# Feed-forward stage as seven half-size block products per matrix, three pairs of 348 tokens

**Profiler page.** One profiled execution on the slowest core, in us unless ns is written; L12 is line 12 of the kernel. 1 busy time (PEld: TensorE's weight loads), 2 busy tenths in 40 slices (PEclk: granted clock), 3 DMA queues, 4 the chain that ended last, 5 costly groups with the idle time before them and its releaser, 6 DMA issues.

```text
span 2862.0 us, 50826 instructions
## 1 busy us (share of the span) xinstructions
PE 2720.5 (95%) x17652; PEld 2587.4 (90%) x17652; DVE 1259.9 (44%) x2438; ACT 926.4 (32%) x1969; POOL 1350.5 (47%) x1844
## 2 busy tenths in 40 slices
PE   5899999996999999997999999999999999999995
PEld 4799999995888888885999999999999999999995
DVE  7643330016666667675551166215621463136302
ACT  4322241123444444442322222222222222222221
POOL 4311113122555555552655556555555555555553
PEclk9899999995999999998999999999999999999998
DMA  5332233234344344333344444443444444444432
GB/s 199 111 105 79 72 84 93 79 96 121 100 114 114 113 113 113 110 107 118 125 132 128 129 128 128 141 131 115 141 140 130 124 140 132 126 135 134 123 113 74
DMA packets 225945, 336.76 MB, mean 118 GB/s; under 512 B 78426, under 2 KB 161562, under 8 KB 223018
## 3 DMA queue, kind: packets, MB, share of 16 engines
q1 hardware_dynamic: 206266, 333.15, 38.0%
q10 hardware_dynamic: 19584, 2.36, 0.5%
HBM read 265.67 MB, written 69.78 MB: 117 GB/s over the span
## 4 chain that ended last, share of the span: by engine, by line
PE 81%; DVE 3%; ACT 1%; issue 1%; DMA 0%; ACTq 0%; SPq 0%; DVEq 0%
PE a_fr L134 9%; PE a_inv L134 9%; PE a_inv L132 8%; PE a_fr L132 8%; PE a_inv L133 8%; PE a_fr L133 8%; PE a_wide_prod_pair L132 3%; PE a_wide_one_one L132 3%; PE a_wide_one_one L134 2%; PE a_wide_one_one L133 2%; PE a_wide_prod_pair L134 2%; PE a_wide_prod_pair L1651 2%; PE a_wide_prod_pair L133 2%; PE a_wide_one_one L1613 1%; PE a_fr L1528 1%; PE a_wide_one_one L1575 1%
## 5 line engine op out<-in xcount | busy, mean ns | idle before, releaser
L940 POOL TENSOR_TENSOR c_w_lo<-c_raw,c_w_hi 128x512 fp32r<-128x512 f32 x640 | 851.2, 1330 | 631.8 <-ACT c_w_hi L963 631.7
L963 ACT ACTIVATE c_w_hi<-c_raw 128x512 fp32r<-128x512 f32 x640 | 405.0, 633 | 1052.0 <-PE a_fr L134 516.2
L134 PE MATMUL a_fr<-c_mid_hi,c_w_lo 128*128 128x416 f32 x1280 | 451.8, 353 | 0.0
L134 PE MATMUL a_inv<-c_h_hi,c_w_lo 128*128 128x416 f32 x1280 | 451.6, 353 | 0.0
L132 PE MATMUL a_inv<-c_h_hi,c_w_hi 128*128 128x416 f32 x1280 | 450.0, 352 | 0.0
L132 PE MATMUL a_fr<-c_mid_hi,c_w_hi 128*128 128x416 f32 x1280 | 448.3, 350 | 0.0
L133 PE MATMUL a_inv<-c_h_lo,c_w_hi 128*128 128x416 f32 x1280 | 447.0, 349 | 0.0
L133 PE MATMUL a_fr<-c_mid_lo,c_w_hi 128*128 128x416 f32 x1280 | 446.7, 349 | 0.0
L1079 DVE COPY c_out<-a_fr 128x416 f32 x40 | 23.7, 592 | 627.3 <-PE a_fr L134 627.3
L2336 POOL TENSOR_TENSOR b_lane_t<-b_lane_a,b_lane_n 128x60 f32<-128x60 f32 (+24 forms) x558 | 161.6, 290 | 190.7 <-DMA b_lane_a<-scratch_at_lanes 148.4
L133 PEld LDWEIGHTS a_fr<-c_mid_lo,c_w_hi 128*128 128x128 f32 x1280 | 240.5, 188 | 4.0
(11 more groups left out here) (275 smaller groups left out, 4612.8 us busy)
## 6 DMA issues: line engine op xcount, KB each, us to landing
c_raw<-in_w_ff SPq DMA_DIRECT2D x320, 512.0 KB, 3.6
scratch_proj<-a_row SPq DMA_DIRECT2D x22, 1152.0 KB
b_qkv<-scratch_proj SPq DMA_DIRECT2D x18, 768.0 KB, 6.0
a_raw<-in_w_in SPq DMA_DIRECT2D x23, 512.0 KB
a_x<-in_x SPq DMA_DIRECT2D x18, 512.0 KB, 3.6
scratch_h_rows<-a_h SPq DMA_DIRECT2D x18, 512.0 KB
b_lane_a<-scratch_at_lanes SPq DMA_DIRECT2D x72, 128.0 KB, 2.7
b_res<-scratch_h_rows SPq DMA_DIRECT2D x18, 512.0 KB, 3.3
```

The costliest lines, as they stand in the source:

```text
L134: return pe.matmul(out, w_lo, x_hi, start=False, stop=last)
L940: pool.tensor_tensor(w_lo[:, p % 2, ks, :], raw[:, p, ks, :], w_hi[:, p % 2, ks, :].bitcast(F32), ALU.subtract).then_inc(w_lo_done, 1)
L963: act.activation(w_hi[:, p % 2, ks, :], raw[:, p, ks, :], ACT.Copy).then_inc(w_hi_done, 1)
```

**Starting point.**

| what | before |
|---|---|
| median time | 2,863.65 us |
| profiled execution (span) | 2,862.0 us |
| TensorE (PE) busy | 2,720.5 us, 95% |
| VectorE (DVE) busy | 1,259.9 us, 44% |
| ScalarE (ACT) busy | 926.4 us, 32% |
| GpSimd (POOL) busy | 1,350.5 us, 47% |
| mean granted TensorE clock | 0.974 of full speed |
| DMA traffic | 336.76 MB, mean 118 GB/s |

**Reference program.**

```python
def post_sublayers(h, mix, w_o, ln1_g, ln1_b, w_ff1, w_ff2, ln2_g, ln2_b):
    h = layer_norm(DEEP_ALPHA * h + mix @ w_o, ln1_g, ln1_b)
    f = jnp.square(jax.nn.relu(h @ w_ff1)) @ w_ff2
    return layer_norm(DEEP_ALPHA * h + f, ln2_g, ln2_b)
```

**Patch.** Each of the two matrices is cut in halves along both of its sides, and the tokens are taken as three pairs of two times 348 (2,088 rows, the last 8 beyond the real ones). A product of two-by-two blocks is then made with seven half-size block products in place of eight, on sums and differences of blocks: the operand quarters are changed in place by VectorE, the products are added up from PSUM by VectorE or copied by ScalarE. Four of the seven products need sums or differences of weight quarters. These are made in the first pair, from a unit and a second unit loaded beside it, and stored in a new DRAM scratch tensor, from which the other two pairs load them. The low parts of the weights are now made by VectorE, and relu and square by ScalarE. The residual rows come in tiles of 116, six per pair. All loops of the stage are written out in full. Around it, some stores of the mixing stage are issued behind the first loads of the feed-forward stage, and the last transposes of the mixing stage are placed behind later rows of matmuls.

```diff
-BLOCK = 416
-BLOCKS = OUT_ROWS // BLOCK
-LN_TILE = BLOCK // 4
+PAIRS, HALF_TOK = 3, 348
+TOK = HALF_TOK // 3
...
+    QUAD = FT // 2
+    KQ, OQ = KT // 2, KT // 2
+    TICKS = QUAD
+    UP, DOWN = 0, 1
+    PRODUCTS = range(7)
+    PHASE = len(PRODUCTS) * TICKS
+    UNITS_M = TICKS // 2
     BUFFERS = 4
-    mid_hi, mid_lo = m.sb("mid_hi", [P, FT, BLOCK], F32R), m.sb("mid_lo", [P, FT, BLOCK], F32R)
-    w_lo = m.sb("w_lo", [P, 2, KT, P], F32R)
-    gain, shift = m.sb("gain", [TOK, D_MODEL]), m.sb("shift", [TOK, D_MODEL])
-    x, y = m.sb("x", [TOK, 2, D_MODEL]), m.sb("y", [TOK, D_MODEL])
-    h_lo = m.sb("h_lo", [P, KT, BLOCK], F32R)
-    ident, eps, spare = m.sb("ident", [P, P]), m.sb("eps", [P, 1]), m.sb("spare", [P, 8])
-    stats, mean_var = m.sb("stats", [TOK, LN_TILES, 2, 6]), m.sb("mean_var", [TOK, LN_TILES, 2])
-    small = m.sb("small", [TOK, LN_TILES, 2])
-    n = Memory(nc, ctx, "c", 150528)
-    out = n.sb("out", [P, KT, BLOCK])
-    piece = n.sb("piece", [P, 2, BLOCK])
+    TILES_N = 2 * HALF_TOK // TOK
...
+    COPIES, ADDITIONS = (0, 2), (1, 3, 4, 5, 6)
+    FINALS = (1, 4, 5, 6)
+    COMBINED = (3, 4)
+    SUMMED = (2, 3, 4, 6)
+    CHANGED = (2, 3, 4, 5)
+    LAST = PAIRS - 1
+    LN_AT = {0: (0, 6), 1: (1, 4), 2: (2, 1), 3: (2, 9), 4: (5, 4), 5: (6, 3)}
+    TAIL_AT = {0: 5, 1: 9, 2: 13}
...
+    def operand(phase, i, k):
+        j, t = ((0, 0), (1, 0), (0, 1), (0, 1), (0, 0), (1, 0), (1, 1))[i]
+        return quarter(phase, k, j, t)
+    def result(phase, o, j, t):
+        if phase == UP:
+            return mid[:, j * QUAD + o, t, :]
+        return out[:, j * OQ + o, t * HALF_TOK:(t + 1) * HALF_TOK]
+    def bank(b, phase, i, r):
+        if phase == UP:
+            late = b == LAST and i == 6 and r >= TICKS - 4
+            return (second_banks if late else first_banks)[r % 4]
+        return (first_banks if (i + (b < LAST)) % 2 == 0 else second_banks)[r]
...
+        def load(number):
+            b, phase, i, u = unit_of(number)
+            p = number % BUFFERS
+            if number >= BUFFERS:
+                sp.wait_ge(w_lo_done, 2 * (number - BUFFERS) + 2)
+            if stores_before(number):
+                sp.wait_ge(sum_out[p], 16 * stores_before(number))
+            if is_summed(number):
+                first = {2: io["w_ff"][phase, 2, u], 3: io["w_sum"][phase, 0, u], 4: io["w_ff"][phase, 0, u],
+                         6: io["w_ff"][phase, 1, u]}[i]
+                second = {2: io["w_ff"][phase, 3, u], 3: io["w_ff"][phase, 0, u], 4: io["w_ff"][phase, 2, u],
+                          6: io["w_sum"][phase, 1, u]}[i]
+                sp.dma_start(raw[:, p, :, :], first).then_inc(raw_in[p], 16)
+                s = sum_number(number)
+                if s >= 2:
+                    sp.wait_ge(summed, s - 1)
+                sp.dma_start(x[:, s % 2, :, :], second).then_inc(x_in[s % 2], 16)
+            else:
+                sp.dma_start(raw[:, p, :, :], source(phase, i, u)).then_inc(raw_in[p], 16)
+        def store_sum(number):
+            b, phase, i, u = unit_of(number)
+            sp.wait_ge(summed, sum_number(number) + 1)
+            sp.dma_start(io["w_sum"][phase, SUMMED.index(i), u], raw[:, number % BUFFERS, :, :]).then_inc(sum_out[number % BUFFERS], 16)
...
-        def unit(n, place, psum, src_hi, src_lo, start, stop, arriving=False):
+        def up_row(b, i, r):
+            half = tick(b, UP, i, r)
+            pe.wait_ge(w_lo_done, half + 1)
+            bank_free(b, UP, i, r)
+            for k in range(KQ):
+                if r == 0:
+                    pe.wait_ge(t_lo_done, t_by(b, UP, i, k))
+                slot, at = t_slot(b, UP, i, k), r % 2 * KQ + k
+                last = three_products(pe, bank(b, UP, i, r)[:, 0:HALF_TOK], w_hi[:, half // 2 % 2, at, :], w_lo[:, half // 2 % 2, at, :],
+                                      t_hi[:, slot, :], t_lo[:, slot, :], k == 0, k == KQ - 1)
+            last.then_inc(rows_done, 1)
+        def down_row(b, i, r):
+            half = tick(b, DOWN, i, r)
+            pe.wait_ge(w_lo_done, half + 1)
+            pe.wait_ge(t_lo_done, t_by(b, DOWN, i, r))
+            slot = t_slot(b, DOWN, i, r)
+            for o in range(OQ):
+                if r == 0:
+                    bank_free(b, DOWN, i, o)
+                at = r % 2 * OQ + o
+                last = three_products(pe, bank(b, DOWN, i, o)[:, 0:HALF_TOK], w_hi[:, half // 2 % 2, at, :], w_lo[:, half // 2 % 2, at, :],
+                                      t_hi[:, slot, :], t_lo[:, slot, :], r == 0, r == QUAD - 1)
+            last.then_inc(rows_done, 1)
...
-        def low(n, p):
-            for half in range(2):
-                ks = slice(half * HALF, half * HALF + HALF)
-                pool.wait_ge(w_hi_done, n * 2 + half + 1)
-                pool.tensor_tensor(w_lo[:, p % 2, ks, :], raw[:, p, ks, :], w_hi[:, p % 2, ks, :].bitcast(F32),
-                                   ALU.subtract).then_inc(w_lo_done, 1)
...
+        def high(half):
+            number = half // 2
+            if number >= TOTAL_UNITS:
+                return
+            p, ks = number % BUFFERS, slice(half % 2 * KQ, half % 2 * KQ + KQ)
+            if half % 2 == 0:
+                act.wait_ge(raw_in[p], 16 * (number // BUFFERS + 1))
+                if is_summed(number):
+                    act.wait_ge(summed, sum_number(number) + 1)
+            if half >= 4:
+                act.wait_ge(rows_done, half - 3)
+            act.activation(w_hi[:, number % 2, ks, :], raw[:, p, ks, :], ACT.Copy).then_inc(w_hi_done, 1)
+        def operand_high(b, phase, i, k):
+            if i in CHANGED:
+                act.wait_ge(t_added, t_added_by(b, phase, i, k))
+            elif phase == DOWN:
+                act.wait_ge(squared, squared_by(b, {0: 1, 1: 5, 6: 4}[i], k))
+            elif i == 0:
+                act.wait_ge(near_in[0], 16 * b + 16)
+            else:
+                act.wait_ge(far_in, 32 * b + 32)
+            if t_slot_free(b, phase, i, k):
+                act.wait_ge(rows_done, t_slot_free(b, phase, i, k))
+            act.activation(t_hi[:, t_slot(b, phase, i, k), :], operand(phase, i, k), ACT.Copy).then_inc(t_hi_done, 1)
...
+        def positive(b, i, o):
+            if i == 4:
+                act.wait_ge(combined, combined_by(b, UP, 4, o))
+            else:
+                act.wait_ge(added, added_by(b, UP, i, o))
+            act.activation(final(i, o), final(i, o), ACT.Relu).then_inc(positive_done, 1)
+        def square(b, i, o):
+            act.wait_ge(positive_done, squared_by(b, i, o))
+            act.activation(final(i, o), final(i, o), ACT.Square).then_inc(squared, 1)
...
+        def low(half):
+            number = half // 2
+            if number >= TOTAL_UNITS:
+                return
+            p, ks = number % BUFFERS, slice(half % 2 * KQ, half % 2 * KQ + KQ)
+            dve.wait_ge(w_hi_done, half + 1)
+            dve.tensor_tensor(w_lo[:, number % 2, ks, :], raw[:, p, ks, :], w_hi[:, number % 2, ks, :].bitcast(F32),
+                              ALU.subtract).then_inc(w_lo_done, 1)
+        def change(b, phase, i, k):
+            near0, near1, far0, far1 = (quarter(phase, k, j, t) for j, t in ((0, 0), (0, 1), (1, 0), (1, 1)))
+            if i == 2:
+                if phase == UP:
+                    dve.wait_ge(near_in[1], 16 * b + 16)
+                    dve.wait_ge(near_in[0], 16 * b + 16)
+                else:
+                    dve.wait_ge(squared, squared_by(b, 6, k))
+                dve.tensor_tensor(near1, near1, near0, ALU.subtract).then_inc(t_added, 1)
+            else:
+                dve.wait_ge(t_added, t_added_by(b, phase, i - 1, k))
+                if i == 3:
+                    if phase == UP:
+                        dve.wait_ge(far_in, 32 * b + 32)
+                    dve.wait_ge(t_hi_done, t_by(b, phase, 2, k))
+                    dve.tensor_tensor(near1, far1, near1, ALU.subtract).then_inc(t_added, 1)
+                else:
+                    dst = near0 if i == 4 else far0
+                    dve.tensor_tensor(dst, near1, dst, ALU.subtract).then_inc(t_added, 1)
+        def operand_low(b, phase, i, k):
+            slot = t_slot(b, phase, i, k)
+            dve.wait_ge(t_hi_done, t_by(b, phase, i, k))
+            dve.tensor_tensor(t_lo[:, slot, :], operand(phase, i, k), t_hi[:, slot, :].bitcast(F32), ALU.subtract).then_inc(t_lo_done, 1)
+        def evacuate(b, phase, i, o, done):
+            first0, first1, second0, second1 = (result(phase, o, j, t) for j, t in ((0, 0), (0, 1), (1, 0), (1, 1)))
+            src = bank(b, phase, i, o)[:, 0:HALF_TOK]
+            dve.wait_ge(rows_done, done)
+            if i == 1:
+                dve.wait_ge(copied, copied_by(b, phase, 0, o))
+                dve.tensor_tensor(first0, second0, src, ALU.add).then_inc(added, 1)
+            elif i in (3, 4):
+                dve.tensor_tensor(second0, second0, src, ALU.add).then_inc(added, 1)
```

(180 more changed lines are left out.)

480 lines of the change are left out of this document (238 added, 242 removed).

**Effect.** The edit saved 4.1% of the run time.

The kernel after the change takes 2,744.84 us (median of four executions, 2,743.99 to 2,750.12), before it 2,863.95 us beside it. The ratio is 0.9589, with a 95% interval of 0.9575 to 0.9603: 119 us faster. The forecast was 2,812 us, between 2,768 and 2,872, so it had the direction right and the size wrong by 67 us.

What follows compares the result with a forecast made beforehand. TensorE was taken to bound the kernel where the change acts. 2,864 - 166 (matmuls) + 102 (weight sums) + 15 (stalls) - 5 (behind the last product) = 2,810 us; predicted 2,812, 8 times in 10 between 2,768 and 2,872.

Steps and rivals of the forecast that it cites:

- TensorE's part of the sum: Feed-forward stage: 8,064 matmuls of 348 columns, one every 0.158 us, take 1,274 us in place of 1,440, 166 us less.
- The price of making the weight sums: First pair: 64 of 112 units take 5.4 us each, 1.6 us more than their matmuls, giving back 102 us.
- A surcharge: First pair's summed units: 5.4 us taken over VectorE's 4.7 to 5.2 us, transfers and VectorE being bursty and in order.
- VectorE's demand: Per summed unit 4.7 to 5.2 us, from 0.52 us for 348 elements, 0.70 for 512, 1.28 for a weight sum.
- The floor by transfers: First pair: a summed unit moves 1.57 MB, at 350 GB/s no less than 4.5 us.
- Stalls in the other two pairs: Products with two additions: VectorE has 1.5 to 2.0 us of work per 1.9 us row, about 15 us given back.
- What is left behind the last product: End of the kernel: three row tiles and not four remain, some 5 us less.
- GpSimd's splitting of the weights: Kernel before the change: GpSimd's splitting instructions, 1,331 ns each, bounded nothing.
- The strongest way to the other side: First pair: loads wait for stores, summed units take 6.6 us or more, 179 us back, 2,887 us; slower 0.14.

**Why the forecast had the direction and not the size.**

In what follows, a product is one of the seven half-size block products of a matrix, numbered 0 to 6; it takes 8 weight units, 16 rows of 12 matmuls each, and lasts 30.5 us undisturbed. Weight sums are made in the first pair, in the products 2, 3, 4 and 6.

The main cause of the measured outcome is the work that TensorE no longer does. 8,064 matmuls of 348 columns start every 0.159 us and take 1,282 us; the 7,680 of 416 columns took 1,450 us. That is 168 us less, on an engine that is never idle in the undisturbed stretches (213.40 us busy of 213.40 us over seven products). With 300 columns in place of 348, and nothing else changed, they started every 0.138 us and the kernel took another 80 us less. The profiled span shrank by 118.8 us: 168 from the matmuls and 14 because the stage starts earlier, less 55 more of idle time and transposes within the stage, 7 more behind it, and about 2 of small differences in distance. The 55 are 29 in the products with weight sums, 27 in the last product and 8 in the first, less 9 because the transposes of row tiles between matmuls take less.

**TensorE's part of the sum (166 us less) was right.** It measured 168 us. It was taken from the distance of matmul starts at 256 and 416 columns (0.12 and 0.19 us), not from the lengths of their records, which overlap.

**The price of making the weight sums (102 us given back) is the step that failed; it was 27 to 29 us.** The forecast took 5.4 us for each of the 64 units whose weights are summed, against 3.8 us of matmuls. They took 4.27 us on average, and with the sums left out the kernel took 27 us less (2,714.6 us; measured on another chip, so the 27 us are from the ratios to the kernel before). Three things made the price too high:

- The worst stretch stood for all. A unit took 5.2 us in product 3 and 4.5 us in product 4 of the first matrix (4.3 and 4.8 us in the second), but 3.9 us in products 2 and 6. The low parts of the weights are made four rows of matmuls ahead of TensorE, and loads are issued up to four units ahead of them, and product 6 stands behind one without sums, so that its eight units are absorbed. The stalls come in the second and third of three such products in a row.
- A surcharge was put on top of the slower limit (5.4 us on 4.7 to 5.2 us of VectorE's work), because both limits come in bursts and in order. With the transfers kept and the additions cut to 8 columns the first pair lost 31.6 us, with the additions kept and the second loads and stores away 17.5 us, and with both 28.8 us: the two losses overlap. In the first matrix the transfers bind in product 3 (41.2 us, and 34.1 us without them), VectorE in product 4 (36.1 us, and 36.0 us without the transfers). In the second matrix product 4 lost 7.8 us with both and about 5.7 us with either alone.
- VectorE's demand was summed from lengths. Its instructions of 348 elements are 0.51 us long and start 0.43 us apart, those of 512 elements are 0.69 us long and take 0.60 us of the engine.

The floor by transfers was nearly right: 1.57 MB at 350 GB/s gives 4.5 us, and the products with sums ran at up to 368 GB/s, which gives 4.3 us. It is a floor for a long run of such units only: those of products 2 and 6 took 3.9 us each. The Trainium skill, page "DMA: Bandwidth & Descriptors", section "Specifications", puts the HBM limit of one core at about 358 GB/s, which is half of the 716 GB/s of a stack for two cores. With one core at work this trace has 368 GB/s over 31 us and 363 GB/s over 35 us, slightly more, and the measurement decides.

**Stalls in the other two pairs (15 us given back) did not come.** Their products last 30.4 to 30.5 us, apart from the transposes of the row tiles and from the last product of all. That VectorE's work fits because its starts are closer than its lengths, and because the four rows of lead even out the products with two additions, is an explanation that no run tested.

**What is left behind the last product (5 us less) came out 34 us the other way.** Only the number of tiles behind it was counted, not how their rows get in. The six loads of 116 rows moved at 105 GB/s in all. In the DMA records each of them has four 4-byte packets, one for each engine that takes part, where a transfer of 128 rows has 16; VectorE waited 23.7 us for them and TensorE 22.0 us for VectorE, which made the last product 57.9 us long, 27 us too long; 2 us of this are matmuls at a granted clock of 0.50 right behind the wait, with starts 0.29 us apart. With the loads split into 112 and 4 rows TensorE waited 6.6 us and the product lasted 42.8 us. The Trainium skill, page "DMA: Bandwidth & Descriptors", section "Why a DMA increments its semaphore by 16 and not by 1", says that a transfer uses the largest number of engines up to 16 that divides the outermost dimension, thus 4 for 116 and 16 for 112 or 128; by that rule, the trace agrees, and so do the 104-row stores of the kernel before, with 13 such packets each. The other 7 us lie behind the last product.

This error hid part of the first one. Had the last product and what follows it gone as forecast, the kernel would have taken about 2,706 us (an estimate: 2,745 less 34 and 5), over 100 us below the forecast; that the miss was only 67 us is luck.

**The start of the stage was left out of the sum; it gave 14 us.** Before, VectorE waited for the first block of operands (8.2 us) ahead of the last normalising step of the mixing stage, and TensorE stood 9.6 us for that step. After the change the same wait is 0.9 us: the first operands are smaller, split by ScalarE, and asked for at 1,323.7 us of the span in place of 1,339.5 us. The first product of the stage gives 8 us of this back: ScalarE stands 8.5 us for the load of a later quarter of the operands, TensorE stands 5.4 us for a copy that ScalarE has behind it, and the matmuls that follow start every 0.29 us for a while, at a granted clock of 0.50. The rest of the 14 us is no more than the spread of that point between executions (1,340 to 1,350 us in seven kernels with the same stages ahead). No run took this part alone.

**That GpSimd's splitting of the weights bounded nothing was true of the kernel before and misleading about the change.** With the low parts made by GpSimd again, the new stage took 2,797.8 us, 52 us more, although GpSimd had time for them: VectorE's subtractions of two SBUF tiles went from 514 to 1,071 ns on average, and its instructions with an operand in PSUM stayed at 506 ns. The move to VectorE adds 0.6 us of work to each row and is worth 52 us all the same. The Trainium skill, "GPSIMD Engine Reference", section "1. Specifications", states that GpSimd shares its SBUF interfaces with VectorE and contends with instructions that have two SBUF inputs; the trace agrees: the kind with two SBUF inputs took twice as long, the kind with one did not change.

The strongest way to the other side, loads that wait for stores from the same buffer until a unit takes 6.6 us, is there in small: SyncE waited 160 us in all for such stores in the first pair, and no unit took more than 5.2 us on average over a product. TensorE's share is within the 29 us; how much of the 29 us is this wait and how much the rate of the DMA engines stays open.

**What to carry to other kernels.**

Price a burst by how long it lasts against the lead of the loads, and for two limits that run side by side start from the larger one, not from their sum or above it. Before an engine is given work that another engine did at leisure, look at what the two share: the old place can cost more through the neighbour than through itself. Choose row counts of tiles so that they divide by 16, or split the transfer, above all where an engine with several duties waits for it in order.

**What the runs showed of the hardware beyond the forecast.**

- A transfer of 116 rows of 4 KB used 4 of 16 DMA engines: 105 GB/s with the DMA engines busy for 0.26 of the time, 4.5 us for 475 KB, against about 234 GB/s and 2 us for the same rows as 112 and 4.
- VectorE's independent instructions of 348 float32 elements have records of 0.51 us and start 0.43 us apart; one that needs the result just before it starts 0.61 us behind it.
- Beside a GpSimd instruction of 1.3 to 1.5 us on SBUF, a VectorE instruction of 348 elements with two SBUF inputs took up to 1.62 us in place of 0.51 us (1,071 ns on average); with one input in PSUM it took 0.51 us throughout.
- All DMA engines together moved 368 and 363 GB/s over stretches of 31 and 35 us, loads and stores mixed.
- After TensorE had stood for 22 us the granted clock was still 0.50 (1.2 GHz) for 4 us, and matmuls of 348 columns started every 0.29 us in place of 0.159 us: about 2 us on top of the wait.
